# Letting a schedule's estimate choose ScalarE or VectorE, pricing transfers higher, and loading one operand a group earlier

### What does this kernel compute?

```python
h = rmsnorm(x, g_mix_pre)
a_val, a_gate, q, k, v, f_logit = split(h @ w_in)          # 512 each, f_logit 8
u = causal_depthwise_conv(a_val * sigmoid(a_gate), conv_w)  # width 31
conv_out = silu(layernorm(u))
log_f = log_sigmoid(f_logit + b_forget)
attn_out = forgetting_attention(q, k, v, log_f)             # 8 heads x 64, causal, decay by cumsum(log_f)
x = x + rmsnorm(concat(conv_out, attn_out) @ w_out)
h = rmsnorm(x, g_ffn_pre)
y = (silu(h @ w_gate) * (h @ w_up)) @ w_down                # 1024 -> 2816 -> 1024
out = x + rmsnorm(y)
```

### Which lines change?

Two helpers, `square` and `evict`, record an operation on ScalarE or VectorE by the estimated end on either; the usual engine keeps it unless the other ends over 2 us sooner. They are used for the squares of the projection stream from the fifth chunk on and for the evictions of K, V and Q there. In the estimate a transfer moves 220 instead of 260 bytes a nanosecond (170 instead of 190 where it converts), and lands 2.4 instead of 1.0 us after its wire time. The load of `cv` is split from that of `at` and goes out after FFN group 4 instead of 5; for the second chunk the load of `at` stands before the flush of the remaining steps of the layer norm instead of behind it.

```diff
     def dma_start(self, out, in_):
-        self.t = ... / (260000.0 if out.dtype == in_.dtype else 190000.0)
+        self.t = ... / (220000.0 if out.dtype == in_.dtype else 170000.0)
...
-            self.landed[op.semkey] = self.wire[eng] + 1.0
+            self.landed[op.semkey] = self.wire[eng] + 2.4
...
+SQ_EDGE = 2.0
+EV_EDGE = 2.0
...
+    def either(act, dve, reads, writes, usual, edge):
+        t = {}
+        for e, fn in (("act", act), ("dve", dve)):
+            c = _Cost(e)
+            fn(c)
+            t[e] = max(P.free[e], P.ready(e, reads, writes)) + c.t
+        other = "dve" if usual == "act" else "act"
+        e = other if t[other] + edge < t[usual] else usual
+        P.op(e, act if e == "act" else dve, reads=reads, writes=writes)
+
+    def square(out, in_, reads, writes):
+        either(lambda e: e.activation(out=out, in_=in_, func=AF.Square), lambda e: e.tensor_tensor(out=out, in0=in_, in1=in_, op=ALU.mult),
+               reads, writes, "act", SQ_EDGE)
+
+    def evict(out, in_, reads, writes, scale=1.0):
+        either(lambda e: e.activation(out=out, in_=in_, func=AF.Copy, scale=scale),
+               (lambda e: e.tensor_copy(out=out, in_=in_)) if scale == 1.0 else
+               lambda e: e.tensor_scalar(out=out, in0=in_, scalar1=scale, scalar2=None, op0=ALU.mult), reads, writes, "dve", EV_EDGE)
...
-        defer("sq", [(lambda k=k: P.op("act", ... func=AF.Square) ...
+        defer("sq", [(lambda k=k: square(sq[:, k, :], xs[:, k, :], [xs.keys[k]], [sq.keys[k]]), [xs.keys[k]], "act") for k in range(8)])
...
-            P.op("dve", ... e.tensor_copy(out=kst[:, hp, :, i % 2, :] ...
+            evict(kst[:, hp, :, i % 2, :], pb[b][:].rearrange("p (a t) -> p a t", a=2), [PB(b)], [kst.keys[2 * hp + i % 2]])
...
-            P.op("dve", ... e.tensor_copy(out=W[:, :, V0 + tb, 0:64] ...
+            evict(W[:, :, V0 + tb, 0:64], pb[b][:].rearrange("p (h d) -> p h d", h=NH), [PB(b)], W.keys)
...
-            P.op("dve", ... e.tensor_scalar(out=qst[:, hp, :], in0=pb[b][:], scalar1=0.125 ...
+            evict(qst[:, hp, :], pb[b][:], [PB(b)], [qst.keys[hp]], 0.125)
...
+    def f_loadc(j):
+        ld("sp", cv, cv[:], conv_s[:, j * CH:(j + 1) * CH].rearrange("(c p) t -> p c t", p=128), reads=[("conv_s", j, cb) for cb in range(4)])
+
     def f_load(j):
-        ld("sp", cv, ...)
         ld("sp", at, at[:], attn_s[:, j * CH:(j + 1) * CH].rearrange("(c p) t -> p c t", p=128), reads=[("attn_s", j)])
...
                 if nxt:
+                    if fg == 4:
+                        f_loadc(j + 1)
                     if fg == 5:
                         yield ("need", j + 1)
                         flush("n2")
+                        f_load(j + 1)
                         if j == 0:
                             flush("ln")
                             flush("cvst")
-                        f_load(j + 1)
```

More of the change, by code:

```diff
@@ L91, in dma_start @@
     def dma_start(self, out, in_):
-        self.t = out.shape[0] * _n(out) * (4 if F32 in (out.dtype, in_.dtype) else 2) / (260000.0 if out.dtype == in_.dtype else 190000.0)
+        self.t = out.shape[0] * _n(out) * (4 if F32 in (out.dtype, in_.dtype) else 2) / (220000.0 if out.dtype == in_.dtype else 170000.0)
 class Prog:
@@ L591, in norm_sq @@
         bulk_flush("x")
-        defer("sq", [(lambda k=k: P.op("act", lambda e: e.activation(out=sq[:, k, :], in_=xs[:, k, :], func=AF.Square),
-                                       reads=[xs.keys[k]], writes=[sq.keys[k]]), [xs.keys[k]], "act") for k in range(8)])
+        defer("sq", [(lambda k=k: square(sq[:, k, :], xs[:, k, :], [xs.keys[k]], [sq.keys[k]]), [xs.keys[k]], "act") for k in range(8)])
     def raw_in(i, k):
@@ L981, in p_kv @@
             yield from proj_T(H, winKV, hp * 128, b, "k")
-            P.op("dve", lambda e, b=b, hp=hp: e.tensor_copy(out=kst[:, hp, :, i % 2, :], in_=pb[b][:].rearrange("p (a t) -> p a t", a=2)),
-                 reads=[PB(b)], writes=[kst.keys[2 * hp + i % 2]])
+            evict(kst[:, hp, :, i % 2, :], pb[b][:].rearrange("p (a t) -> p a t", a=2), [PB(b)], [kst.keys[2 * hp + i % 2]])
             if hp == 1 and i == 4:
@@ L1003, in p_kv @@
                              lambda k: WK["v"](k) + [H.keys[k]], b)
-            P.op("dve", lambda e, b=b, tb=tb: e.tensor_copy(out=W[:, :, V0 + tb, 0:64], in_=pb[b][:].rearrange("p (h d) -> p h d", h=NH)),
-                 reads=[PB(b)], writes=W.keys)
+            evict(W[:, :, V0 + tb, 0:64], pb[b][:].rearrange("p (h d) -> p h d", h=NH), [PB(b)], W.keys)
             if (own and j > 1 and tb == 0 and not last) or (i == NCH - 2 and tb == 3):
@@ L1012, in p_kv @@
         if i == NCH - 2:
+            f_loadc(0)
             f_load(0)
@@ L1031, in p_own @@
                 continue
-            P.op("dve", lambda e, b=b, hp=hp: e.tensor_scalar(out=qst[:, hp, :], in0=pb[b][:], scalar1=0.125, scalar2=None, op0=ALU.mult),
-                 reads=[PB(b)], writes=[qst.keys[hp]])
+            evict(qst[:, hp, :], pb[b][:], [PB(b)], [qst.keys[hp]], 0.125)
             if hp == 0 and not last and i > 1:
@@ L1095, in resid @@
         return f
+    def f_loadc(j):
+        ld("sp", cv, cv[:], conv_s[:, j * CH:(j + 1) * CH].rearrange("(c p) t -> p c t", p=128), reads=[("conv_s", j, cb) for cb in range(4)])
     def f_load(j):
-        ld("sp", cv, cv[:], conv_s[:, j * CH:(j + 1) * CH].rearrange("(c p) t -> p c t", p=128), reads=[("conv_s", j, cb) for cb in range(4)])
         ld("sp", at, at[:], attn_s[:, j * CH:(j + 1) * CH].rearrange("(c p) t -> p c t", p=128), reads=[("attn_s", j)])
```

### What does the profiler show before the change?

How to read it: one execution, slowest core, us unless ns; L and a number is a source line. 1 busy time by engine, 2 the same in 40 slices (tenths; PEclk the granted TensorE clock), 3 DMA queues, 4 the chain that set the end, 5 groups by cost and what they waited for, 6 DMA issues and landing times.

```text
span 2388.9 us, 53898 instructions; the slowest of 8 cores (2376.9 to 2388.9 us)
## 1 busy us (share of the span) xinstructions
PE 2246.5 (94%) x19812; PEld 1083.4 (45%) x19812; DVE 1057.9 (44%) x1708; ACT 1576.4 (66%) x1401; POOL 491.4 (21%) x865
## 2 busy tenths in 40 slices
PE   8898998999999798999999999999999999999997
PEld 3443444444444344444444444444444444444444
DVE  4746556455544533434244242425324242544554
ACT  3255766776776776777777777777777777772321
POOL 0431331313222101230131122023012201301000
PEclk9999999999999899999999999999999999999998
DMA  7985765867759767457445645644564564455553
GB/s 176 205 180 130 202 158 152 201 142 193 176 126 203 165 163 194 109 154 213 124 131 166 192 120 149 207 122 129 171 194 109 150 202 126 125 150 182 147 180 108
DMA packets 231165, 383.77 MB, mean 161 GB/s; under 512 B 35072, under 2 KB 158208, under 8 KB 228864
## 3 DMA queue, kind: packets, MB, share of 16 engines
q1 hardware_dynamic: 195056, 295.87, 43.5%
q0 software_dynamic: 35424, 84.34, 17.2%
q10 hardware_dynamic: 432, 0.11, 0.0%
HBM read 350.19 MB, written 72.02 MB: 177 GB/s over the span
## 4 chain that ended last, share of the span: by engine, by line
PE 71%; ACT 11%; issue 6%; DVE 5%; DMA 4%; POOL 1%; SPq 1%; DVEq 0%; ACTq 0%; POOLq 0%
PE pbig L473 71%; ACT s_pt L1372 5%; DMA s_xs<-xT 1%; ACT s_sq L592 1%; ACT L489 1%; DVE s_vst L767 1%; SPq L438 1%; ACT s_pt L1377 1%; DMA u_s<-s_ust 1%; POOL s_ssA L514 1%; ACT s_rstd L489 1%; DMA s_qr<-q_s 1%; DMA s_kr<-k_s 1%; POOL s_pt L1381 1%; DVE s_hT L573 1%
## 5 line engine op out<-in xcount | busy, mean ns | idle before, releaser
L1372 ACT ACTIVATE s_pt<-pbig,s_bias 128x2048 bf16<-128x2048 f32 x512 | 1006.2, 1965 | 413.1 <-PE pbig L473 398.1
L473 PE MATMUL pbig<-s_h,s_wr 128*128 128x512 bf16 x2816 | 668.5, 381 | 6.0 <-DVE s_sa L1161 6.0
L473 PEld LDWEIGHTS pbig<-s_h,s_wr 128*128 128x128 bf16 x2816 | 253.0, 98 | 365.0 <-issue 108.2
L473 PEld LDWEIGHTS pbig<-s_vr,s_pt 128*128 128x128 bf16 x8832 | 344.5, 98 | 156.5 <-issue 35.3
L473 PE MATMUL pbig<-s_vr,s_pt 128*128 128x65 bf16 x8832 | 365.6, 194 | 13.3 <-DVE s_atok L1412 6.7
L473 PE MATMUL pbig<-s_qr,s_kr 64*128 64x512 bf16 x1024 | 308.0, 381 | 46.9 <-ACT s_pt L1372 27.7
L1161 DVE SCALAR_TENSOR_TENSOR s_sa<-s_th,pbig 128x512 f32<-128x512 f32 x176 | 120.9, 687 | 481.6 <-ACT s_th L1160 421.5
L473 PE MATMUL pbig<-s_qw,s_kr 64*128 64x512 bf16 x1024 | 309.4, 382 | 0.0
L1381 POOL TENSOR_SCALAR_AFFINE_SELECT s_pt<-s_pt 128x128 bf16<-128x128 bf16 x256 | 88.1, 344 | 846.7 <-ACT s_pt L1377 799.2
L473 PE MATMUL pbig<-s_actA,s_wr 128*128 128x512 bf16 (+1 forms) x1072 | 253.7, 370 | 1.6 <-DVE s_sa L1161 1.1
L514 POOL TENSOR_TENSOR s_ssA<-s_ssA,s_sqr 128x512 f32<-128x512 f32 x91 | 123.5, 1357 | 445.3 <-ACT s_sqr L507 441.6
(11 more groups left out here) (175 smaller groups left out, 2261.1 us busy)
## 6 DMA issues: line engine op xcount, KB each, us to landing
s_wr<-wg_b SPq DMA_DIRECT2D x88, 512.0 KB, 4.3
s_wr<-wu_b SPq DMA_DIRECT2D x88, 512.0 KB, 4.5
s_wr<-wd_b SPq DMA_DIRECT2D x128, 352.0 KB, 3.3
s_vr<-v_s SPq DMA_DIRECT2D x288, 130.0 KB, 3.5
s_kr<-k_s SPq DMA_DIRECT2D x448, 64.0 KB, 3.8
s_xs<-xT POOLq DMA_DIRECT2D x48, 512.0 KB, 7.2
s_u<-u_s POOLq DMA_DIRECT2D x32, 540.0 KB, 11.3
s_x<-xT POOLq DMA_DIRECT2D x32, 512.0 KB, 6.9
```

What stands on the lines that cost most here:

```text
L473: P.op("pe", lambda e: e.matmul(out, lhsT=lhsT, rhs=rhs, start=start, stop=stop, **kw), reads=reads, writes=[wkey])
L1372: P.op("act", lambda e: e.activation(out=p[:], in_=pbig[:, 0:4, :], func=AF.Exp, bias=bias[:, c, h:h + 1], scale=1.0), reads=bk + bias.key ...
```

### What were the times without the change?

| | before |
|---|---|
| time, median of 3 | 2392.04 us (2391.91 to 2393.94) |
| the profiled execution | 2390.47 us, span of its slowest core 2388.9 us |
| TensorE busy | 2246.5 us, 94% |
| VectorE busy | 1057.9 us, 44% |
| ScalarE busy | 1576.4 us, 66% |
| GpSimd busy | 491.4 us, 21% |
| chain that ended last | TensorE 71%, ScalarE 11%, issue 6%, VectorE 5%, DMA 4% |
| TensorE's granted clock | 0.97 of full in 0 to 200 us, 0.96 in 200 to 400, 1.00 in 400 to 600, 0.97 in 600 to 850, 0.98 in 850 to 1100, 1.00 from 1100 to 2200 us |

### What was expected?

TensorE, busy 94% of the span, was taken as the bound. Early load 4 to 5 us, engines 4 to 5 less 1 or 2, prices 0 to 2: about 7 us of 2392, giving 2385 us, range 2372 to 2397.

### Did it help?

Change in run time: -0.36%.

With the change the kernel took 2385.47 us (median) against 2393.94 us before in the same sessions, a ratio of 0.9964 with a 95% interval of 0.9953 to 0.9976: about 8.5 us, or 0.36%, faster. Some executions were disturbed by a lower clock on one die: without them the two medians are 2384.70 and 2392.19 us, 7.5 us apart, and the ratios leave them out as well, so an experiment is judged by its ratio and not by a raw median.

A forecast was written before the change was run, and what follows sets the result against it.

The forecast's parts named there:

- The term of the early load: FFN load of the convolution's output, one group earlier: most of TensorE's 5.5 us wait goes, 4 to 5 us gained.
- The term of the engines: Projections: half of TensorE's waits for squares and V evictions go, 4 to 5 us, less 1 or 2 lost by exponentials.
- The term of the transfer prices: Whole stream: later estimated landings reorder work everywhere, 0 to 2 us gained, with scatter of 5 us either way.
- The counter-case: Later landings hold attention back, exponentials bunch, their waits grow by half or more: about 2400 us; chance of slower 0.18.

### Why was the prediction right, and where its steps were not?

The prediction said 2385 us, and the kernel took 2385.47 us, 0.36% less than before. One of its three causes, the choice of engine, for which it counted 2 to 4 us, is the main one; the early load, from which it expected 4 to 5 us, came to almost nothing; and the transfer prices worked in another way than it said. That the sum came out is in part luck: its three terms add up to 6 to 11 us, 8.5 in the middle, where it wrote about 7, and what the early load did not bring, the other two brought beyond their forecast.

**Main cause.** The gain lies in the projection stream between the second and the fourth own chunk, about 128 to 340 us: that stretch fell from 210.6 to 203.7 us (median of eight cores), 6.9 us, where the mean span of the eight cores in the same two executions fell by 7.5 us (2383.8 to 2376.3). TensorE's waits in it fell from 20.2 to 15.3 us. Its clock loss, the time weighted by how far the granted clock was under full, fell from 8.3 to 5.1 us; the prediction had no term for it. Two parts of the change act on this stretch and add up there, within its scatter of 2 us: with the choice of engine alone it took 206.0 us, with the transfer prices alone 207.2, with both and the early load 203.7.

What the choice of engine does is clearest in a part of 29 us late in the stretch. It takes 26.4 us on all eight cores of each of the four kernels in which squares may go to VectorE, and 27.8 to 29.2 us on all cores of the four in which they may not (28.9 before, as a mean). There, read on one core, VectorE takes one of eight squares, ScalarE makes the norm's factor from their sum about 2.3 us sooner, and attention's output, which stands in VectorE's queue behind a step that reads this factor, no longer keeps TensorE waiting (1.89 us before). That is about 2.5 us of the stretch. Letting only the evictions move took away the waits for V (2.3 to 0.3 us, means of the cores), which the change has lost too.

What the prices do lies at one place in the middle. ScalarE works through its queue in order: before the change it stood idle for 4.81 us on core 4 for a square whose piece of x had not landed, with an exponential behind it that came about 3 us late. With the prices alone that square stands behind the exponential, and the place takes 15.1 us instead of 16.3 (means of the cores); with the choice alone it takes 15.9, with the whole change 14.5. The Trainium skill, "Trainium Architecture — The Big Picture", says in "Inside one NeuronCore" that each engine has its own instruction stream and that the engines meet only through semaphores; the trace agrees: while ScalarE stood idle for that transfer TensorE worked on, and lost 1.92 us only where it needed the late exponential.

**The term of the early load failed.** The prediction read TensorE's 5.5 us of waits for the convolution's output as 4 to 5 us to be gained. With that load alone moved a group ahead, the ratio of the times was 1.0003 (0.9985 to 1.0021). The wait for the convolution's output is gone, but TensorE then waits for attention's output, 2.4 us between the first and the third FFN chunk against 0.3 before: the two transfers were issued together and landed together (median 6.7 and 7.6 us before), and the matmul group reads both. The step that was wrong is to count the whole wait for one transfer as a gain, when a second transfer that the same matmuls need lands no earlier: about 1 us of the 4 to 5 was left.

**The term of the engines was right in place and size, not in what it removes.** The prediction expected 10 to 20 operations to move; 19 did. It counted half of the waits for squares and V evictions. In the stretch of the projections, averaged over the cores, the choice alone took away the V evictions' waits (2.3 to 0.1 us) and those for exponentials (5.7 to 1.8 us) and attention's outputs (1.9 to 0), but waits for squares rose from 4.6 to 9.2 us. So the waits for squares, of which half were to go, grew, and what fell were those for exponentials, where a loss of 1 or 2 us was expected, for attention's outputs and for V. The 4.6 us of the choice in the stretch are the 2 to 4 us that were forecast, or a little more; the whole time gave a ratio of 0.9990 (0.9979 to 1.0001), which does not quite exclude no gain, and 0.9976 (0.9964 to 0.9989) with the early load beside it.

**The term of the transfer prices was wrong in its manner.** The prediction counted 0 to 2 us and feared a reordering of everything, 5 us either way. Alone, the prices change TensorE's order at one place, the second FFN chunk's output projection, and ScalarE's there and where a square waits for x in the projections. The latter place is where they gain: with choice and early load kept, taking the prices back moved the stretch from 203.7 to 206.2 us, 1.6 us of it at this place. The counter-case, attention held back so that waits for exponentials grow by half, did not come: 44.6 us with the prices alone against 45.6 before. Alone they gave a ratio of 0.9996 (0.9984 to 1.0007), so their worth in the whole time is not shown.

**What is open.** The choice of engine, the early load and the prices alone give 0.9990, 1.0003 and 0.9996, in sum 0.11% where the whole is 0.36%. The intervals, each about 0.1% either way or wider, allow both a plain sum with errors and a real gain from their joint use; the times do not decide. The mean span of the eight cores, over the executions that the ratios use, is steadier than that of the slowest. Against the kernel before it is lower by 2.7 us with the choice alone (give or take 1.5, two standard errors), 1.6 (1.8) with the early load alone, 1.1 (1.6) with the prices alone and 7.8 (2.6) with choice and early load together. So the choice alone does gain, and the question of the joint use stays open. How the fall divides between waits and clock is not separated either: the clock loss follows the waits, and no run changed one without the other. One profiled execution of each kernel was read, and it carries about 2 us of scatter in the stretch (208.7 and 210.6 us for two kernels that run the compute engines in the same order).

### What carries over to other kernels?

When a program's order is fixed by an estimate, look for instructions that it puts at the head of an in-order queue before their data is there: here a higher price for transfers removed idle time of 1.1 to 5.0 us at one place on all eight cores, though the prices alone did not move the whole time. Before moving one load ahead, see what the same consumer waits for next: of two loads that landed together and fed one group of matmuls, moving one alone gained about 1 us (no run moved both). When several parts act on one short stretch, cut the trace at matmuls that all kernels share, on every core: here a part of 29 us showed a gain of 2.5 us on all eight cores, where the slowest core's time left each part alone unresolved. Such a cut also weighs the places: the one that catches the eye, with 4.81 us of idle time on one core, gave 1.8 us (mean of the cores).

### What did the runs show of the hardware that was not expected?

Two waits of TensorE were followed by a lower clock, and so cost more than themselves. On core 4 before the change, with two waits of 1.92 and 4.37 us, TensorE was busy for 2.49 us of one window of 5 us at a granted clock of 1.00, for 1.22 us of the next at 0.59, and for all of the third at 0.72; then the clock read 1.00 again. The values lie between the two levels, 1.2 and 2.4 GHz, so part of each window stood on the lower one. The eight matmuls that sum the squares took 3.37 us there (from 255.80 us), and 1.90 us at 301.73 us, where the granted clock was 1.00. The Trainium skill, "TensorE: Matmul & The Clock Gate", describes in "HAM oscillation — how this bites in real kernels" how a wait for data lets the clock fall so that the following work starts slow; the trace agrees, with 0.72 in a window in which TensorE was busy for all of the 5 us. Over the stretch of 128 to 340 us the clock loss was 8.3 us before and 5.1 after (means of the cores).

Eight cores with the same program spread over 12 us (2376.9 to 2388.9 us before), and nearly all of the spread is there by the time the FFN begins: its first output projection starts between 751.7 and 763.5 us, while from the second chunk's to the last chunk's all cores take 1244.5 to 1247.6 us.
